# Final sums of a streaming encoder step: gain multiply on GpSimd, row scaling on ScalarE, picked rows in two loads a tile

### What is the reference?

```python
def rmsnorm(x, g):
    y = x * lax.rsqrt(jnp.mean(x * x, axis=-1, keepdims=True) + NORM_EPS)
    return y * g

def trunk_layer(h, ...):            # 512 prompt rows and 32 sample rows of 1024
    m, ... = parallel_mixers(rmsnorm(h, norm_mix_g), ...)
    h = h + m @ w_out
    h = h + memory_cross_attention(rmsnorm(h, norm_x_g), ...)
    h = h + hier_moe(rmsnorm(h, norm_ffn_g))     # top 2 of 32 experts, weighted
    return h, ...

y_prompt = rmsnorm(hp, norm_final_g)
y_sample = rmsnorm(hs, norm_final_g)
```

### Which lines change?

The picked rows of a tile come in two loads, the first rows (`k = 0`) on SyncE's queue and the second on ScalarE's, each with a semaphore of its own. VectorE keeps the two sums and the reciprocal. GpSimd multiplies the summed row by `gain_rows` into the buffer of the first picked rows, and ScalarE multiplies that by the row factor; the store reads that buffer. ScalarE does the scaling of tile t-1 behind the square and root of tile t. An activation with `Sqrt` on one column stands ahead of ScalarE's wait for the scatters.

```diff
--- before.py
+++ after.py
@@ -2414,6 +2414,28 @@
         res = [froom.take(TOP_K, D) for _ in range(TT)]
         y_sq, ss, rstd = froom.take(D), froom.take(TT), froom.take(TT)
 
+        def load_picks(eng, t, k):
+            m = tokens(t)
+            eng.dma_start(res[t][0:m, k], y_picks[k * N + t * P:k * N + t * P + m]).then_inc(S[f"y_in{k}_{t}"], 16)
+
+        def row_factor(act, t):
+            m = tokens(t)
+            act.wait_ge(S["y_sum"], 2 * t + 2)
+            act.activation(y_sq[0:m], h_tok[0:m, t, :], ACT.Square, accum_out=ss[0:m, t:t + 1]).then_inc(S["y_ss"], 1)
+            act.wait_ge(S["y_ss"], t + 1)
+            act.activation(rstd[0:m, t:t + 1], ss[0:m, t:t + 1], ACT.Sqrt, bias=eps_c[0:m], scale=1.0 / D).then_inc(S["y_rms"], 1)
+
+        def row_scaled(act, t):
+            m = tokens(t)
+            act.wait_ge(S["y_gained"], t + 1)
+            act.wait_ge(S["y_rrms"], t + 1)
+            act.activation(res[t][0:m, 0], res[t][0:m, 0], ACT.Copy, scale=rstd[0:m, t:t + 1]).then_inc(S["y_done"], 1)
+
+        def row_inverse(dve, t):
+            m = tokens(t)
+            dve.wait_ge(S["y_rms"], t + 1)
+            dve.reciprocal(rstd[0:m, t:t + 1], rstd[0:m, t:t + 1]).then_inc(S["y_rrms"], 1)
+
         with nc.Block() as block:
             @block.sync
             def _(sp):
@@ -2426,12 +2448,11 @@
                 for j in range(2):
                     sp.wait_ge(S[f"m_out{j}"], 16 * (PAIRS // 2))
                 for t in range(TT):
-                    m = tokens(t)
-                    sp.dma_start(res[t][0:m], y_picks.rearrange("(k n) d -> n k d", k=TOP_K)[t * P:t * P + m]).then_inc(S[f"y_in{t}"], 16)
+                    load_picks(sp, t, 0)
                 for t in range(TT):
                     sp.wait_ge(S["y_done"], t + 1)
                     dst = O["y_prompt"][0, t * P:(t + 1) * P, :] if t < TT - 1 else O["y_sample"][0]
-                    sp.dma_start(dst, h_tok[0:tokens(t), t, :]).then_inc(S["y_out"], 16)
+                    sp.dma_start(dst, res[t][0:tokens(t), 0]).then_inc(S["y_out"], 16)
                 sp.wait_ge(S["y_out"], 16 * TT)
 
             @block.gpsimd
@@ -2448,6 +2469,11 @@
                     if i:
                         scatter_y(pool, i - 1)
                 scatter_y(pool, PAIRS - 1)
+                pool.wait_ge(S["slot_gain_in"], 16)
+                for t in range(TT):
+                    m = tokens(t)
+                    pool.wait_ge(S["y_sum"], 2 * t + 2)
+                    pool.tensor_tensor(res[t][0:m, 0], h_tok[0:m, t, :], gain_rows[0:m], ALU.mult).then_inc(S["y_gained"], 1)
 
             @block.scalar
             def _(act):
@@ -2456,12 +2482,16 @@
                     if i + 1 < PAIRS:
                         silu(act, i + 1)
                     keep_h(act, i)
+                act.activation(tiny[:, 3:4], eps_c, ACT.Sqrt)
+                for j in range(2):
+                    act.wait_ge(S[f"m_out{j}"], 16 * (PAIRS // 2))
                 for t in range(TT):
-                    m = tokens(t)
-                    act.wait_ge(S["y_sum"], 2 * t + 2)
-                    act.activation(y_sq[0:m], h_tok[0:m, t, :], ACT.Square, accum_out=ss[0:m, t:t + 1]).then_inc(S["y_ss"], 1)
-                    act.wait_ge(S["y_ss"], t + 1)
-                    act.activation(rstd[0:m, t:t + 1], ss[0:m, t:t + 1], ACT.Sqrt, bias=eps_c[0:m], scale=1.0 / D).then_inc(S["y_rms"], 1)
+                    load_picks(act, t, 1)
+                for t in range(TT):
+                    row_factor(act, t)
+                    if t:
+                        row_scaled(act, t - 1)
+                row_scaled(act, TT - 1)
 
             @block.tensor
             def _(pe):
@@ -2487,24 +2517,17 @@
                     if i + 2 < PAIRS:
                         keep_x(dve, i + 2)
                     keep_y(dve, i)
-                dve.wait_ge(S["slot_gain_in"], 16)
-                for t in range(TT + 1):
-                    if t < TT:
-                        m = tokens(t)
-                        dve.wait_ge(S[f"y_in{t}"], 16)
-                        for k, w in enumerate((w1, w2)):
-                            if k:
-                                dve.wait_ge(S["y_sum"], 2 * t + 1)
-                            dve.scalar_tensor_tensor(out=h_tok[0:m, t, :], in0=res[t][0:m, k], scalar=w[0:m, t:t + 1], in1=h_tok[0:m, t, :],
-                                                     op0=ALU.mult, op1=ALU.add).then_inc(S["y_sum"], 1)
+                for t in range(TT):
+                    m = tokens(t)
+                    for k, w in enumerate((w1, w2)):
+                        dve.wait_ge(S[f"y_in{k}_{t}"], 16)
+                        if k:
+                            dve.wait_ge(S["y_sum"], 2 * t + 1)
+                        dve.scalar_tensor_tensor(out=h_tok[0:m, t, :], in0=res[t][0:m, k], scalar=w[0:m, t:t + 1], in1=h_tok[0:m, t, :],
+                                                 op0=ALU.mult, op1=ALU.add).then_inc(S["y_sum"], 1)
                     if t:
-                        u = t - 1
-                        m = tokens(u)
-                        dve.wait_ge(S["y_rms"], u + 1)
-                        dve.reciprocal(rstd[0:m, u:u + 1], rstd[0:m, u:u + 1]).then_inc(S["y_rrms"], 1)
-                        dve.wait_ge(S["y_rrms"], u + 1)
-                        dve.scalar_tensor_tensor(out=h_tok[0:m, u, :], in0=h_tok[0:m, u, :], scalar=rstd[0:m, u:u + 1], in1=gain_rows[0:m],
-                                                 op0=ALU.mult, op1=ALU.mult).then_inc(S["y_done"], 1)
+                        row_inverse(dve, t - 1)
+                row_inverse(dve, TT - 1)
 
 
 # ---- launch: one core; inputs and outputs as the reference has them ----
```

### What did one profiled run look like?

The page is one execution under the profiler, slowest core; times in us unless marked ns, Lnnn a source line. Parts: engine busy times, 40 slices in busy tenths (PEclk is TensorE's granted clock), DMA queues, the critical chain, the costliest instruction groups (busy, mean ns, idle before and its releaser), DMA issues. The chain is left out here.

```text
span 1504.8 us, 35829 instructions
## 1 busy us (share of the span) xinstructions
PE 1371.9 (91%) x16149; PEld 1130.0 (75%) x16149; DVE 643.9 (43%) x970; ACT 570.8 (38%) x801; POOL 154.8 (10%) x272
## 2 busy tenths in 40 slices
PE   6999999897999999799999889999897599999990
PEld 5999999887999899688888789998886233333330
DVE  6333333672566656444555465522334122222225
ACT  6455545322656666424353563424314000000002
POOL 2000000100200011000000000000000133333320
PEclk8999999998999999899999999999997699999996
DMA  5333332301323333300000424641214799999945
GB/s 181 85 85 85 91 92 71 93 2 50 90 83 87 86 86 102 112 4 11 5 4 5 150 78 126 199 128 43 98 43 151 282 397 398 374 390 391 347 172 186
DMA packets 168393, 205.54 MB, mean 137 GB/s; under 512 B 24628, under 2 KB 148210, under 8 KB 155698
## 3 DMA queue, kind: packets, MB, share of 16 engines
q1 hardware_dynamic: 150626, 185.68, 36.0%
q0 software_dynamic: 15248, 15.48, 3.1%
q10 hardware_dynamic: 2368, 2.10, 0.5%
HBM read 242.55 MB, written 27.23 MB: 179 GB/s over the span
## 5 line engine op out<-in xcount | busy, mean ns | idle before, releaser
L242 PE MATMUL ps<-rounded,w_hi 128*128 128x272 f32 (+1 forms) x1200 | 353.0, 294 | 12.4 <-PEq L73 7.1
L243 PE MATMUL ps<-rounded,w_hi 128*128 128x272 f32 (+1 forms) x1200 | 349.6, 291 | 0.0
L244 PE MATMUL ps<-rounded,w_lo 128*128 128x272 f32 (+1 forms) x1200 | 348.7, 291 | 0.0
L242 PEld LDWEIGHTS ps<-rounded,w_hi 128*128 128x128 f32 (+1 forms) x1200 | 227.8, 190 | 21.3 <-issue 17.1
L244 PEld LDWEIGHTS ps<-rounded,w_lo 128*128 128x128 f32 (+1 forms) x1200 | 227.7, 190 | 0.3
L243 PEld LDWEIGHTS ps<-rounded,w_hi 128*128 128x128 f32 (+1 forms) x1200 | 227.3, 189 | 0.6
L229 DVE TENSOR_TENSOR w_lo<-ring,w_hi 128x1024 fp32r<-128x1024 f32 (+1 forms) x75 | 90.8, 1214 | 177.7 <-ACT w_hi L224 177.7
L224 ACT CAST w_hi<-ring 128x1024 fp32r<-128x1024 f32 (+1 forms) x75 | 77.7, 1038 | 150.0 <-DMA ring<-in_w_in 149.9
L1565 PE MATMUL ps<-rounded,d_high 128*128 128x272 f32 x384 | 114.3, 298 | 3.5 <-DVE rounded L1485 2.6
L1566 PE MATMUL ps<-rounded,d_high 128*128 128x272 f32 x384 | 112.2, 292 | 0.0
L1567 PE MATMUL ps<-rounded,d_low 128*128 128x272 f32 x384 | 112.0, 292 | 0.0
(11 more groups left out here) (421 smaller groups left out, 2220.1 us busy)
## 6 DMA issues: line engine op xcount, KB each, us to landing
ring<-in_w_in SPq DMA_DIRECT2D x72, 512.0 KB, 3.9
arena<-in_expert_w_gate SPq DMA_DIRECT2D x32, 1024.0 KB, 8.1
arena<-in_expert_w_up SPq DMA_DIRECT2D x32, 1024.0 KB, 10.5
arena<-in_expert_w_down SPq DMA_DIRECT2D x32, 1024.0 KB, 10.8
arena<-in_w_out SPq DMA_DIRECT2D x8, 512.0 KB, 4.0
arena<-in_wk_x SPq DMA_DIRECT2D x8, 512.0 KB, 3.8
arena<-in_wv_x SPq DMA_DIRECT2D x8, 512.0 KB, 4.2
arena<-in_wq_x SPq DMA_DIRECT2D x8, 512.0 KB, 4.3
```

The lines of the kernel that those rows point to most:

```text
L242: pe.matmul(out, w_hi[j][:, k, 0:m], xh, start=(k == 0), stop=False)
L243: pe.matmul(out, w_hi[j][:, k, 0:m], xl, start=False, stop=False)
L244: mm = pe.matmul(out, w_lo[j][:, k, 0:m], xh, start=False, stop=(k == FT - 1))
```

### How fast was the old version?

| what | us |
|---|---|
| median of 3 runs | 1508.46 |
| lowest, highest run | 1502.99, 1510.71 |
| span of the profiled execution | 1504.8 |
| loads of picked rows issued, in that execution | 1477.0 to 1479.7 |
| first sum starts | 1482.2 |
| last sum ends | 1499.4 |
| store of the last tile issued | 1502.4 |

### What did the forecast say?

VectorE was taken to bound the kernel's end; +9.6 us for multiplies, -3.9 for gain passes, -0.5 for table load and reciprocals, +0.7 for the tail gave about +6 on 1508.5: 1514 us predicted, range 1505 to 1519.

### What happened to the run time?

Change in run time: +0.44%.

The changed kernel took 1512.45 us, median of 7 runs (1509.48 to 1518.6), against 1506.76 us for the kernel before (7 runs, 1502.99 to 1510.71). The ratio is 1.0044, with a 95% interval of 1.0025 to 1.0064: about 6.6 us slower, between 3.8 and 9.6. The two medians themselves are 5.7 us apart. VectorE was no idle engine at the end of the kernel before: its share of the last slice of the page is 5 tenths, not a low one.

What follows compares the result with a forecast made beforehand.

Steps and rivals of the forecast that it cites:

- Taking turns: End of kernel: GpSimd's two-input multiply and VectorE's two-input sums exclude each other; GpSimd gets in once a tile.
- case of no conflict: GpSimd's multiply runs freely beside the sums: last sum some 3.5 us sooner, kernel about 1505.5 us; no separate chance given.
- The price of the multiply: GpSimd's 128x1024 gain multiply, estimated at about 2.4 us, between a 0.95 us memset and at most 3.9 us.
- the full multiply four times before the last sum: GpSimd's multiply holds up VectorE once a tile, four times ahead of the last sum: +9.6 us.
- the three gain passes, the table load and the reciprocals: Savings ahead of the last sum: three VectorE gain passes -3.9 us, the wait for table load with reciprocals -0.5 us.
- The tail behind the last sum: After the last sum, two ScalarE scalings of about 1.06 us replace one reciprocal and one gain pass: +0.7 us.

### Why was the prediction right in its time, and which of its terms were wrong?

The forecast was 1514 us, about 6 us more than before, most likely within half a per cent. Measured was 1512.45 us, and 1.0044 times the kernel before (1.0025 to 1.0064), about 6.6 us more. The direction and the size held. The terms of the sum did so only in part, since one was too large and one was missing, and the two errors worked against each other. That the total came out so close is partly luck.

**The main cause.** The kernel got slower because of what was put on GpSimd, by two mechanisms. With the gain multiply back on VectorE, and the split loads and ScalarE's scaling kept, the kernel took 1507.61 us, 1.0009 times the kernel before (0.9990 to 1.0029), and the time from the issue of the first load to the end fell from 36.5 to 29.3 us, against 27.8 us before. Against that kernel, GpSimd's part in the tail is 7.3 us: 4.8 of them are its drain at the end, and the other 2.5 are the turns that the two engines take, over what the gain pass costs on VectorE itself. By the medians the same step is worth 4.8 us; the division is that of single traces.

**Taking turns: right.** The prediction read from a small GpSimd copy (0.74 us beside a two-input VectorE operation, 0.19 us alone) that the multiply and the sums would exclude each other. They did: the sum behind each multiply took 3.18 us and not 1.28. With a memset of the same size in the multiply's place, which reads nothing, the sums took 1.28 us, the last sum ended 4.0 us sooner than in the kernel before, and the last store was issued 3.4 us sooner; the prediction had put its case of no conflict at some 3.5 us for the last sum. The Trainium skill, "SBUF — State Buffer", section "SBUF: two separate sides", states both halves of this, an exclusive lock for the whole instruction, and for VectorE operations with two SBUF inputs only against a GpSimd operation that reads SBUF; the two runs agree with it.

**The price of the multiply: right, by a wide bracket.** The estimate was 2.4 us for 128x1024, the middle between a memset of that size (0.95 us) and a figure by the column of a small multiply (put at 3.9 us; its rows give 3.8, and 4.0 with the fixed part). A middle of bounds that far apart hits by luck. The multiply took 2.34 us for 128x1024 where it started ahead of the sum, and 2.33 us for the last tile's 32x1024 with nothing beside it. The Trainium skill, "GPSIMD Engine Reference", section "Performance versus the Vector engine", gives 4497 ns for 2048 columns of an add; an estimate by half of that, 2.25 us, lies close to the measured 2.33.

**The term that was mis-sized.** The prediction charged the full multiply four times before the last sum (+9.6) and took off 4.4 for the three gain passes, the table load and the reciprocals: +5.2 us. The last sum ended 3.2 us later. A multiply cost VectorE only 1.9 us, four times 7.6: it began beside the first sum of the next tile, which kept its time, and lengthened just the second (3.18 - 1.28). Two small terms were off as well and cancel. The first sum started 0.4 us sooner, and of the 0.5 us put down for the table load and the reciprocals only 0.1 is left by difference, as the reciprocals stay on VectorE.

**The tail behind the last sum: right in size.** Two scalings on ScalarE in place of a reciprocal and a gain pass were put at +0.7 us; from the end of the last sum to the last store it was +0.6 us (3.6 against 3.0).

**The term that was missing.** The prediction let the kernel end with the landing of the last store. In the changed kernel SyncE was through at 1502.8 us in the profiled execution, and the barrier opened only at 1507.6 us, 0.4 us after GpSimd's drain was over (1507.2), which ended 7.9 us behind its last multiply: +4.8 us. A drain is the instruction with which an engine waits for its own work before the barrier. Before, the same 7.9 us ran from the last scatter and were over 22 us before the end. Two runs show that the drain is the cause. A memset of one column on GpSimd behind the last sum, put into the old kernel, lengthened the tail by 3.0 us. One more drain right behind the last scatter of the changed kernel took SyncE's wait at the barrier from 4.9 back to 0.2 us and shortened the tail by 4.2 us, to 32.4 us; the last sum ended 0.6 us later there. That kernel took 1.0023 times the time before (1.0007 to 1.0038).

**The balance.** The sum of the prediction was about +6 us. All that lies ahead of the landing of the last store came to +4.0 us in the profiled tail, and the drain, which it didn't count, to +4.8 us. Together that is 8.7 us in that execution, and 6.6 us by the repeated runs.

**What remains.** In the four traces with split loads the first sum started 0.2 to 0.5 us sooner behind the issue of the loads. The tail with the gain multiply on VectorE is still 1.5 us longer than before; it has ScalarE's two scalings behind the last sum, and four gain passes ahead of that sum instead of three. Whether the split loads are of use alone was not measured. The measured difference (6.6 us, 3.8 to 9.6) and that of the single tail (8.7 us) agree within the interval, but the medians moved less than the tails in every comparison here, and no run tells why. Why the first drain behind the indirect transfers takes 7.9 us, no run here tells.

### What carries over to other kernels?

Work moved from VectorE to GpSimd isn't free where both read two inputs from SBUF in the same stretch: here each multiply of 2.3 us cost VectorE 1.9 us, more than the 1.28 us pass that it took away. A memset in its place cost the sums nothing. The barrier at the end of a block opened only after the last drain, so before giving an engine a late operation, look at when its drain ends in the trace, even where the wait table names another engine. On a GpSimd that has issued indirect transfers, put a drain of its own where the engine is idle anyway; it took 4.2 us off the tail of this kernel.

### What did the runs show of the hardware that was not expected?

GpSimd's first drain behind the indirect transfers of the last block ended 7.9 us after its last operation in all six kernels that were traced. That operation was the issue of the last scatter (ended at 1474.6, drain at 1482.6 in the kernel before), a memset of one column, a memset of 1024 columns, or the multiply. Where a drain right behind the last scatter had taken the 7.9 us, the next one, behind five multiplies, ended 0.1 us after the last.

Being the first drain of a block isn't enough for this price. In the kernel before, three earlier blocks have no indirect transfers, and their first GpSimd drains ended 0.6, 0.1 and 1.2 us behind the engine's last operation, which ended at 272.1, 275.0 and 624.1. The drains, from the barrier lines of those blocks:

```profile
L394 POOLq DRAIN  x1: 1891/1891/1891, 270.8 to 270.8; - x1
L717 POOLq DRAIN  x1: 1034/1034/1034, 274.1 to 274.1; - x1
L988 POOLq DRAIN  x1: 1857/1857/1857, 623.5 to 623.5; - x1
```

The price thus goes with the block that has the indirect transfers. No run took them away, so that they are its cause is likely and not shown.
